# Value pages in eight places, output slab 0 behind them, whole first inputs, and two rows spread by TensorE

**Profiler page.** The page is one execution under the profiler, slowest core; times in us unless marked ns, Lnnn a source line. Parts: engine busy times, 40 slices in busy tenths (PEclk is TensorE's granted clock), DMA queues, the critical chain, the costliest instruction groups (busy, mean ns, idle before and its releaser), DMA issues.

```text
span 822.0 us, 10883 instructions; the slowest of 8 cores (816.0 to 822.0 us)
## 1 busy us (share of the span) xinstructions
PE 778.4 (95%) x4333; PEld 535.2 (65%) x4333; DVE 591.7 (72%) x682; ACT 434.5 (53%) x527; POOL 156.5 (19%) x127
## 2 busy tenths in 40 slices
PE   7999999999979999999998999999999999999885
PEld 7998989999845698565554555555555554555443
DVE  3466689894523245999886878888778787787796
ACT  2333122202312122888885677677666666666785
POOL 2156467681135300000110111101000000000000
PEclk9999999999999999999999999999999999999998
DMA  8999987889998999999999999999999999999991
GB/s 249 330 328 327 306 255 248 259 245 317 301 335 262 302 334 336 325 337 339 329 339 318 344 343 345 331 336 348 343 335 332 338 344 336 330 342 341 338 346 42
DMA packets 41526, 257.68 MB, mean 313 GB/s; under 512 B 5006, under 2 KB 5134, under 8 KB 15234
## 3 DMA queue, kind: packets, MB, share of 16 engines
q1 hardware_dynamic: 31638, 222.34, 80.9%
q0 software_dynamic: 9472, 33.99, 13.0%
q10 hardware_dynamic: 366, 0.66, 0.3%
HBM read 255.90 MB, written 1.07 MB: 313 GB/s over the span
## 4 chain that ended last, share of the span: by engine, by line
DMA 41%; PE 27%; DVE 14%; ACT 4%; issue 3%; POOL 2%; DVEq 0%; ACTq 0%; POOLq 0%
DMA weight_slot<-wide 20%; DMA weight_slot_keys<-wide 16%; PE acc L1088 14%; PE acc L809 7%; DVE w_lo L1814 4%; PE acc L885 4%; DVE s_raw L1626 3%; DMA page<-cache_v,rows 3%; DVE w_lo_more L1814 2%; DVE page L1624 2%; DMA page<-cache_k,rows 2%; ACT w_hi L1306 2%; PE ps_on L906 2%; POOL page L728 1%; DVE w_lo L1549 1%
## 5 line engine op out<-in xcount | busy, mean ns | idle before, releaser
L1814 DVE TENSOR_TENSOR w_lo<-weight_slot,w_hi 128x1024 fp32r<-128x1024 f32 x94 | 112.5, 1221 | 32.5 <-ACT w_hi L1306 31.7
L1306 ACT ACTIVATE w_hi<-weight_slot 128x1024 fp32r<-128x1024 f32 x94 | 97.5, 1057 | 54.4 <-DMA weight_slot<-wide 50.0
L1088 PE MATMUL acc<-w_hi,in_hi 128*65 128x512 f32 x288 | 115.3, 400 | 8.6 <-DVE w_lo L1814 7.9
L1088 PE MATMUL acc<-w_hi,in_lo 128*65 128x512 f32 x288 | 113.7, 395 | 0.0
L1088 PE MATMUL acc<-w_lo,in_hi 128*65 128x512 f32 x288 | 113.1, 393 | 0.0
L1088 PE MATMUL acc<-w_hi,hid_hi 128*65 128x512 f32 x192 | 78.9, 411 | 6.6 <-DVE w_lo L1814 6.2
L1088 PE MATMUL acc<-w_hi,hid_lo 128*65 128x512 f32 x192 | 75.6, 394 | 0.0
L1088 PE MATMUL acc<-w_lo,hid_hi 128*65 128x512 f32 x192 | 75.5, 393 | 0.0
L772 POOL TENSOR_TENSOR relu_sq<-relu 65x512 f32<-65x512 f32 x16 | 22.2, 1390 | 268.3 <-ACT relu L1393 268.3
L809 PE MATMUL acc<-x_chunk,weight_slot 128*128 128x129 f32 x544 | 64.8, 279 | 6.9 <-DMA weight_slot<-w_in 5.9
L809 PEld LDWEIGHTS acc<-x_chunk,weight_slot 128*128 128x128 f32 x544 | 63.1, 194 | 8.6 <-DVE x_chunk L1466 4.4
(11 more groups left out here) (294 smaller groups left out, 1583.8 us busy)
## 6 DMA issues: line engine op xcount, KB each, us to landing
weight_slot<-wide SPq DMA_DIRECT2D x63, 1024.0 KB, 18.0
weight_slot_pages<-wide SPq DMA_DIRECT2D x30, 1024.0 KB, 17.4
weight_slot<-w_in SPq DMA_DIRECT2D x27, 1024.0 KB, 10.7
weight_slot_dead<-wide SPq DMA_DIRECT2D x22, 1024.0 KB, 18.0
weight_slot_sums<-wide SPq DMA_DIRECT2D x22, 1024.0 KB, 17.7
weight_slot_keys<-wide SPq DMA_DIRECT2D x21, 1024.0 KB, 18.0
weight_slot_mix<-w_in SPq DMA_DIRECT2D x7, 1024.0 KB, 10.9
x_rest<-x_rest SPq DMA_DIRECT2D x4, 770.0 KB, 12.7
```

The lines of the kernel that those rows point to most:

```text
L1088: ins = pe.matmul(acc[0:TO, bank, :], x[:, t, :], w[:, k * BANK:(k + 1) * BANK], start=(m == FIRST_PIECE[e] and k == 0 and ins is None), s ...
L1306: act.activation(wide_hi(m), slot[slot_of(s)][:, at:at + PIECE], ACT.Copy).then_inc(whi_done, 1)
L1814: dve.tensor_tensor(wide_lo(m), slot[slot_of(s)][:, at:at + PIECE], wide_hi(m).bitcast(F32), ALU.subtract).then_inc(wlo_done, 1)
```

**Starting point.**

| | before |
|---|---|
| time, median of 3 runs (lowest to highest) | 847.69 us (831.91 to 853.45) |
| time of the profiled execution | 823.81 us |
| its span, slowest core | 822.0 us |
| PE, DVE, ACT, POOL busy | 778.4, 591.7, 434.5, 156.5 us |
| moved by DMA | 257.68 MB, mean 313 GB/s |
| share of the chain of waits: DMA, PE, DVE | 41%, 27%, 14% |

**Task.**

```python
def trunk_layer(h, p_i, ...):
    z = rmsnorm(h, g_mix) @ w_in                 # q | k | v | u | v_g
    o = rmsnorm(attend(q, k, v, lam), g_sub) * (1.0 - lam_init)
    sg = gelu(z_u) * (tril(w_s) @ rmsnorm(gelu(z_g), g_v) + b_s)   # per group and chunk
    h = h + concat([o, sg]) @ w_out
    h = h + square(relu(rmsnorm(h, g_ffn) @ w_up)) @ w_down
    gate = sigmoid(rmsnorm(h, g_ple) @ w_ple_gate)
    h = h + (p_i @ w_ple_proj) * gate
    return h, k, v, gv
# attend: softmax(s1) - lam * softmax(s2), ALiBi bias; for a sample the keys and
# values are the cache's pages and the new token's own
# y = rmsnorm(h, g_final)
```

**Modification.**

- Value pages have eight places. Six are those of the keys, in another order; two are a new tensor, `page_dead`, over `k_t`, `dist` and `s_raw`. The fetches into these two wait for the keys' scores and their maximum.
- Slot dead is filled first when all value pages were weighed. Output slab 0 goes into the slot whose pages are weighed first, and is issued behind the v slabs 2 and 3, no longer ahead of them.
- The first chunk of inputs and the first slab are each one transfer instead of two halves, the chunk first, the gains behind it.
- `b_row` and `g_final` are loaded as one row. A matmul with a row of ones spreads each over the partitions, and ScalarE copies the result out of PSUM.

```diff
...
 def wide_slots():
-    order = [SLOT_DEAD, SLOT_PAGES + 2, SLOT_PAGES, SLOT_PAGES + 1, SLOT_WT, SLOT_LOW]
+    order = [SLOT_PAGES + 1, SLOT_PAGES + 2, SLOT_PAGES, SLOT_DEAD, SLOT_WT, SLOT_LOW]
     order += SLOTS_OF_UNITS[OUT0 - SLOT_PAGES:]
...
 RING = 6
+V_PLACES = (2, 3, 4, 5, 0, 1, 6, 7)
 PAGE_K, PAGE_V = "k", "v"
...
     order += [(PAGE_V, g) for g in range(NPG)]
-    return [(kind, g, n % RING) for n, (kind, g) in enumerate(order)]
+    return [(kind, g, g % RING if kind == PAGE_K else V_PLACES[g % len(V_PLACES)]) for kind, g in order]
 FETCHES = page_fetches()
...
     return min(2 * h + (4 if second else 3), 2 * H)
-PAGE_PLACE_ENDS = [max(g for kind, g, place in FETCHES if kind == PAGE_V and place // 2 == i) for i in range(3)]
+PAGE_PLACE_ENDS = [max(g for kind, g, place in FETCHES if kind == PAGE_V and place // 2 == i) for i in range(4)]
...
+G_SPREAD_AT = OUTS + 10
 PIECE_K = 2
...
         dead_map = top.again()
+        page_dead = dead_map.again().tensor("page_dead", [P, 2, H * QK])
         slot += [dead_map.tensor("weight_slot_dead", [P, KT * P]), slot_wt, slot_low, slot_mix]
...
         def page_at(kind, g):
-            return page[:, page_place(kind, g), :]
+            place = page_place(kind, g)
+            return page[:, place, :] if place < RING else page_dead[:, place - RING, :]
         def half(i):
...
                 elif slot_of(s) == SLOT_DEAD:
-                    sp.wait_ge(own_kept, H)
-                    sp.wait_ge(s_left, H)
-                    sp.wait_ge(max_part, 1)
+                    sp.wait_ge(v_used, PAGE_PLACE_ENDS[3] + 1)
                 elif slot_of(s) == SLOT_WT:
...
                 sp.dma_start(x_rest[:, x_part(i), :], t_in["x_rest"][:, x_part(i), :]).then_inc(x_rest_in[i], 16)
+            sp.dma_start(x_chunk[:, :, :], t_in["x_chunk"]).then_inc(chunk_in, 16)
             sp.dma_start(gains[:, :], t_in["gains"]).then_inc(gains_in, 16)
-            sp.dma_start(x_chunk[:, half(0), :], t_in["x_chunk"][:, half(0), :]).then_inc(chunk_in[0], 16)
-            sp.dma_start(slot[0][:, 0:HALF_K * P], slab_source(0)[:, 0:HALF_K * P]).then_inc(first_half_in, 16)
-            sp.dma_start(x_chunk[:, half(1), :], t_in["x_chunk"][:, half(1), :]).then_inc(chunk_in[1], 16)
-            sp.dma_start(slot[0][:, HALF_K * P:], slab_source(0)[:, HALF_K * P:]).then_inc(slab_in[0], 16)
-            for s in range(1, K0):
+            for s in range(K0):
                 slab(s)
                     rest(REST_BEHIND.index(s))
-            for s in range(K0, V0 + 2):
+            for s in range(K0, V0 + 4):
                 slab(s)
             slab(OUT0)
-            slab(V0 + 2)
-            slab(V0 + 3)
             slab(OUT0 + 1)
...
                     sp.wait_ge(attn_ready, NORMS)
-                    sp.dma_start(g_final[:, :], t_in["g_final"].to_broadcast([TO, D])).then_inc(g_final_in, 16)
+                    sp.dma_start(g_final[0:1, :], t_in["g_final"]).then_inc(g_final_in, 16)
             for j in range(OUTS - 1):
...
                 pool.memset(halves[m * HD:(m + 1) * HD, m, :], 1.0).then_inc(pool_set, 1)
-            pool.wait_ge(chunk_in[1], 16)
+            pool.wait_ge(chunk_in, 16)
             pool.dma_start(table[0:1, :], t_in["table"]).then_inc(table_in, 16)
...
                     pool.wait_ge(k_used if before[0] == PAGE_K else v_used, before[1] + 1)
+                elif page_place(kind, g) >= RING:
+                    pool.wait_ge(own_kept, H)
+                    pool.wait_ge(s_left, H)
+                    pool.wait_ge(max_part, 1)
                 pool.indirect_dma_start(
...
                     pe.wait_ge(chunk_scaled, 1)
-                    pe.wait_ge(first_half_in, 16)
-                    w = slot[0][:, :].rearrange("p (k n) -> p k n", n=P)
-                else:
-                    w = take_slab(s)
+                w = take_slab(s)
                 for k in range(KT):
                         pe.wait_ge(chunk_scaled, 2)
-                        take_slab(s)
                     if s == V0 and k % SLAB_K == 0:
...
                 weigh_pairs(PAIRS_IN_SUMS[ft])
+                if ft == 3:
+                    pe.wait_ge(gate_const_in, 16 * GATE_CONSTS)
+                    pe.wait_ge(max_ready, 1)
+                    pe.matmul(ps_o, ones[0:1, :], b_row[0:1, :, :].rearrange("p g n -> p (g n)"),
+                              start=True, stop=True).then_inc(b_spread, 1)
                 i, f = ft // SLAB_K, ft % SLAB_K
...
                             pe.wait_ge(p_own_in, 16)
-                            pe.wait_ge(seq_done, 1)
+                            pe.wait_ge(g_final_ready, OUTS)
                         for k in range(PKT):
...
                 ins.then_inc(turned_done, 1)
+            def spread_g_final():
+                pe.wait_ge(g_final_in, 16)
+                pe.wait_ge(res_ready, OUTS)
+                pe.wait_ge(seq_done, 1)
+                pe.wait_ge(b_row_ready, 1)
+                for j in range(OUTS):
+                    pe.matmul(proj[j][0:TO, :], ones[0:1, 0:TO], g_final[0:1, j * BANK:(j + 1) * BANK],
+                              start=True, stop=True).then_inc(g_spread, 1)
             for m in range(PIECES):
+                if m == FIRST_PIECE[G_SPREAD_AT]:
+                    spread_g_final()
                 wide_piece(m)
...
                 return act.activation(dst, src, ACT.Sqrt, bias=eps[0:n, :], scale=1.0 / width)
+            act.wait_ge(chunk_in, 16)
             for i in range(2):
-                act.wait_ge(chunk_in[i], 16)
                 act.activation(chunk_sq[:, half(i), :], x_chunk[:, half(i), :], ACT.Square).then_inc(chunk_squared, 1)
...
                     act.dma_start(ws_t[:, :, :], t_in["ws_t"]).then_inc(gate_const_in, 16)
-                    act.dma_start(b_row[:, :, :], t_in["b_own"].to_broadcast([P, G, OWN])
+                    act.dma_start(b_row[0:1, :, :], t_in["b_own"]
                                   ).then_inc(gate_const_in, 16)
...
                                    ).then_inc(gv_nat, 1)
+                if ft == 5:
+                    act.wait_ge(b_spread, 1)
+                    act.activation(b_row[:, :, :].rearrange("p g n -> p (g n)"), ps_o, ACT.Copy
+                                   ).then_inc(b_row_ready, 1)
                 if ft == 8:
...
                                scale=1.0 / D).then_inc(row_root, 1)
+            def g_final_out(j):
+                act.wait_ge(g_spread, j + 1)
+                act.activation(g_final[:, j * BANK:(j + 1) * BANK], proj[j][0:TO, :], ACT.Copy
+                               ).then_inc(g_final_ready, 1)
                     split_hi(m)
+                if 0 <= m - FIRST_PIECE[G_SPREAD_AT] - 6 < 2 * OUTS and m % 2 == 0:
+                    g_final_out((m - FIRST_PIECE[G_SPREAD_AT] - 6) // 2)
                 if m == SQUARES_AT:
...
             dve.wait_ge(mixed, 1)
+            dve.wait_ge(b_row_ready, 1)
             for g in range(G):
...
                 if j == 0:
-                    dve.wait_ge(g_final_in, 16)
+                    dve.wait_ge(g_final_ready, OUTS)
                 cols = slice(j * BANK, (j + 1) * BANK)
...
```

More of the change, by code:

```diff
@@ L484, in build_layer @@
         group_done = sem("group_done")
-        chunk_in = [sem(f"chunk_in{s}") for s in range(2)]
+        chunk_in = sem("chunk_in")
         lam_in = sem("lam_in")
-        first_half_in, gains_in, const_in = sem("first_half_in"), sem("gains_in"), sem("const_in")
+        gains_in, const_in = sem("gains_in"), sem("const_in")
         gate_const_in = sem("gate_const_in")
@@ L506, in build_layer @@
         own_kept = sem("own_kept")
-        page_in = [sem(f"page_in{s}") for s in range(RING)]
+        page_in = [sem(f"page_in{s}") for s in range(len(V_PLACES))]
         k_times_q, k_times_pool = sem("k_times_q"), sem("k_times_pool")
@@ L523, in build_layer @@
         ws_ready, mixed = sem("ws_ready"), sem("mixed")
+        b_spread, b_row_ready = sem("b_spread"), sem("b_row_ready")
+        g_spread, g_final_ready = sem("g_spread"), sem("g_final_ready")
         gate_part, u_gelu, gate_ready = sem("gate_part"), sem("u_gelu"), sem("gate_ready")
```

**Effect.** The edit saved 1.2% of the run time.

| | before | changed |
|---|---|---|
| median of 7 runs (lowest to highest) | 846.45 us (831.02 to 853.45) | 837.90 us (820.12 to 842.39) |
| ratio, 95% interval | | 0.9879 (0.9858 to 0.9899) |
| the same comparison repeated on another chip, means of 10 and 5 runs | 824.9 us | 815.8 us, 0.9893 (0.9871 to 0.9914) |
| moved by DMA | 257.68 MB | 256.89 MB |

The change makes the kernel 1.1 to 1.2% faster, some 9 to 10 us.

A forecast was written before the change was run, and what follows sets the result against it. The prediction took the bytes still to come in, at 338 GB/s from 415 us, to set the end. 4.5 us of queue time plus 2.3 us of saved bytes made 6.8 us: 847.7 to about 841 us, range 824 to 853.

The forecast's parts named there:

- Direction, class and range: Whole kernel: 847.7 becomes 841 us, range 824 to 853; chance 0.85 within 2%, 0.10 faster, 0.05 slower.
- Main cause: Value page weighing, 240 to 280 us: page requests wait for places, queues idle 5.9 us; about 4.5 us expected back.
- What ends the kernel: From 415 to 785 us DMA engines are full at 338 GB/s; only fewer bytes or less earlier queue idling helps.
- The bytes: Final gain and gate bias loads shrink to one row each: 0.79 MB less, 2.3 us; spreading them costs nothing.
- The start: Whole first chunk and slab: first matmul some two microseconds later, second half no later; put at zero.
- The step that failed: Adding the page stage's 4.5 us and the saved loads' 2.3 us to 6.8 us for the kernel's time.
- The other side: Slab 0 waits for a late page, holds back slabs; queues idle some 15 us more, 860 us or more; slower 0.05.

**Why the prediction was nearly right, and what it left out.**

**Direction, class and range.** I forecast 841 us from 847.7, 6.8 us or 0.8% less, within 2%. The ratio was 0.9879 (0.9858 to 0.9899), some 10 us, and 0.9893 (0.9871 to 0.9914), 9 us, in a repetition. The direction and the range hold; the size was a quarter to a third too small.

**Main cause.** The largest part of the gain, about half of it, is queue time won in the stage where value pages are weighed. The kernel before asked for a page only when one of six places came free: a request followed TensorE's release, then 12.9 us of transfer held the chain, and from 240 to 270 us core 3 moved 265, 263 and 300 GB/s. With two more pages ahead and the output slab behind them, TensorE waits for no page, the transfers of the changed kernel's core 1 run at 326, 310 and 311 GB/s, and the stage takes 133.5 us in place of 138.2 (mean of eight cores). By 415 us a core had moved some 2.0 MB more (mean of the eight), 5.9 us at 338 GB/s. With the places and the order changed alone, the stage was 5.6 us shorter, the stage behind it as long as before (499.3 and 499.4 us), and the kernel took 0.9951 (0.9929 to 0.9974) and 0.9945 (0.9925 to 0.9965) of the time before in two comparisons. I had put this term at 4.5 us, out of 1.98 MB that the queues left unmoved; by the ratios it measured 4.0 and 4.5 us.

I had put the idle queues down to the six places alone. That left out a share of the output slab: its 1 MB was asked for ahead of the pages. With the slab moved behind them and still only six places, TensorE's page waits fell from 2.8 to 5.3 us a core to at most 2.2 us, on three cores to none, though the requests still waited 50 to 55 us for TensorE. The added places then keep the queues supplied while the slab is gone.

**What ends the kernel.** I said that from 415 us on only bytes count. With 4.19 MB more loaded in the up stage, and no other work, the kernel was 9.1 us slower (two undisturbed runs against four). That supports the mechanism, at 2.2 to 2.4 us per MB and not the 3.0 that my sum used; why it is less stays open.

**The bytes.** The two broadcast loads were 0.79 MB, and I put them at 2.3 us. Alone they gave 0.9978 (0.9962 to 0.9994), 1.8 us. A detail of this term was wrong: I wrote that the matmuls and copies fall where the engines have slack. `g_final`'s lie in the wide stage, where they do. `b_row`'s matmul lies in the page stage, where TensorE, once its waits are gone, sets the pace: 1.05 us on the chain, and the stage is 133.5 us with it and 132.6 without.

**The start.** I put the loading of the first chunk and the first slab whole at zero, and alone it gave 0.9994 (0.9970 to 1.0018). In the traces the stage of the keys ended earlier wherever kernels with whole and with halved inputs ran undisturbed on one chip: at 180.7 us against 182.2 and 182.4, at 181.1 against 182.5 twice, and at 182.2 against 183.3 (means of the eight cores). So the term may be worth 1 to 1.5 us and not zero; the times do not resolve it.

**The step that failed.** I summed the terms on one core and took the sum for the time. The three parts alone give 6.4 us by their ratios, close to my 6.8, and the mean of the eight cores' spans fell by 6.7 us (818.0 to 811.3; 7.0 us on another chip). That the sum meets this mean so closely is in part luck: the bytes gave 1.8 us for my 2.3, and the start perhaps 1 to 1.5 us for my zero. And the metric is the slowest of eight cores. That core stood 5.0 us above the mean before and 2.7 us after, in 10 and 5 runs; on another chip 5.3 and 2.2. In numbers this makes up what was missing, 2.3 us. Why the slowest core came nearer is not shown. The page stage grew more even: before, it took 136.4 to 140.2 us from core to core, and 133.5 to 134.0 after. But places and order alone have as even a stage, and their slowest core still stands 3.9 us above the mean (4.1 on another chip, where the kernel before has 4.3).

**The other side.** I feared that slab 0 would hold back the slabs in line behind it. A relative of that case does exist: with slab 0 behind the pages but only six places, the queues fell to 202 GB/s at 270 to 280 us on one core, and the one undisturbed run took 825.3 us, against a mean of 824.0 us before.

**What to carry to other kernels.**

Where a later stage is bound by bytes, look for the stretches ahead of it in which the queues run below their rate, and price the missing bytes; here the 1.98 MB read from the trace of the kernel before came back as 2.0 MB more by 415 us, of whose 5.9 us some 4 to 4.5 reached the time. A space that holds a slab long before its use is better lent to data needed at once, as long as it stays filled: the two moves together gained, and moving the slab without filling its space left the queues idle later. A sum made on one core's trace says nothing of how far the slowest core stands from the rest, here 5.0 us before and 2.7 us after; read the stage on all cores.

**What the runs showed of the hardware.**

A page wait cost TensorE more than the wait. On core 3 of the kernel before TensorE sat idle for 3.57 us behind a page. Columns: start and length in us, engine, line, operation, tiles and shapes, count, and in brackets the idle time before it and what ended it.

```profile
...
233.45 1.93 PE L906 MATMUL ps_on<-page,probs 128*32 128x512 f32 x8 [3.57 <-DMA page<-cache_v,rows]
...
```

The same stretch by busy time, with the granted clock behind the engines (columns: stretch and its length in us; busy us and instructions of PE, PE's weight loads, DVE, ACT and POOL; granted clock; DMA share; GB/s):

```profile
...
225.00:230.00 5.00, 4.88 (x24) 2.71 (x22) 1.16 (x4) 0.03 (x1) 2.96 (x4) 1.00 0.95 316
230.00:233.00 3.00, 0.00 (x0) 0.00 (x0) 1.89 (x2) 1.03 (x1) 0.00 (x0) 0.87 1.00 339
233.00:237.00 4.00, 3.55 (x14) 1.81 (x15) 0.00 (x0) 0.53 (x1) 1.05 (x2) 0.50 1.01 353
237.00:240.00 3.00, 3.00 (x10) 2.36 (x9) 0.00 (x0) 0.07 (x1) 0.82 (x1) 0.66 1.04 335
240.00:243.00 3.00, 3.00 (x17) 1.53 (x17) 1.35 (x2) 0.00 (x0) 0.97 (x2) 1.00 0.97 326
...
```

The granted clock was 0.50 (1.2 GHz of 2.4) from 233 to 237 us and back at 1.00 by 240. The eight weighing matmuls took 1.93 us, the four that turn `g_act` 1.05 us and the next group 4.03 us, where the changed kernel's core 1 takes 0.99, 0.59 and 2.80 us for the same: 2.6 us more, beside the 3.6 us of the wait. That agrees with the stage: on this core it took 139.8 us, 7.2 us more than the 132.6 us with the places and order changed alone, of which 4.8 us are its two waits for pages. TensorE: Matmul & The Clock Gate of the Trainium skill says in Part 1 that the halved clock is the default and that activity lifts it; this trace agrees, and the changed kernel, which has no such wait, keeps 1.00 in the same stretch (core 1, every one of these windows from 225 to 243 us).

The chips differ: the kernel before took 824.0, 832.0 and 824.9 us on three of them, each a mean of undisturbed runs. A difference of 1% between kernels can only be read from runs on one chip.
